# Eight w_ada buffers, other gates for the first w_in units, and h of chunks 2 and 3 without VectorE

## The edit

The ring for w_ada grows from 4 to 8 buffers, at places that later hold upad, xsh, and a slot for weights. The loads for blocks 4 to 7 go out in one row, after the first w_in unit has landed, and no longer between VectorE's groups. The first w_in unit is let in when chunk 0 of x has landed (before: the first half of chunk 1), the second when w_ada of block 6 has landed (before: block 5). The four memsets of upad move behind the second w_in unit. In `in_apply`, which writes h of chunks 2 and 3, blocks 2 and 6 leave VectorE: GpSimd writes blocks 1, 4 and 6, ScalarE the other five.

```diff
-        NWR = 4
-        wada = [f32ap(M + O_WADA + i * 8192, 2048) for i in range(NWR)]
-        B_wada = [[mbuf("wada%d_%d" % (i, h), O_WADA + i * 8192 + h * 4096, 4096) for h in range(2)] for i in range(NWR)]
+        NWR = 8
+        O_WR = [M + O_WADA + i * 8192 for i in range(4)] + [O_X, O_X + 8192, M + 53376, O_U]
+        wada = [f32ap(o, 2048) for o in O_WR]
+        B_wada = [[xbuf("wada%d_%d" % (i, h), O_WR[i] + h * 4096, 4096) for h in range(2)] for i in range(NWR)]
...
-        load_x(0, 1)
+        tok_x0 = load_x(0, 1)
...
-            for jj in range(4):
-                sch.op("pool", lambda e, jj=jj: e.memset(upad[:, jj * UW: jj * UW + 32], 0.0), writes=[B_upad0[jj]])
             crit_load(0)
             crit_load(1)
             tok_x1 = load_x(1, 0)
             load_x(1, 1)
             crit_load(2)
             crit_load(3)
-            sch.wait_tok("pool", tok_x1)
+            sch.wait_tok("pool", tok_x0)
             load_half(0, 0)
-            load_half(0, 1)
+            tok_w0 = load_half(0, 1)
+            sch.wait_tok("sp", tok_w0)
+            for k in range(4, KD):
+                tok = crit_load(k)
+                if k == 6:
+                    tok_c6 = tok
...
-                if k + NWR < KD:
-                    tok = crit_load(k + NWR)
-                    if k + NWR == KD - 3:
-                        tok_c5 = tok
...
-            sch.wait_tok("pool", tok_c5)
+            sch.wait_tok("pool", tok_c6)
             tok_w1 = load_half(1, 0)
             load_half(1, 1)
+            for jj in range(4):
+                sch.op("pool", lambda e, jj=jj: e.memset(upad[:, jj * UW: jj * UW + 32], 0.0), writes=[B_upad0[jj]])
...
                 for k in ks:
                     in_tmp(r, k)
-                    in_h(r, k, ("act", "pool", "dve", "act")[k % 4])
+                    in_h(r, k, "pool" if k in (1, 4, 6) else "act")
```

## What the kernel has to compute

```python
c_act = silu(c)                                        # (B, D), D = 1024
mod = c_act @ w_ada + b_ada                            # (B, 6 D)
sh1, sc1, gt1, sh2, sc2, gt2 = split(mod, 6)
h = modulate(rmsnorm(x, norm1_g), sh1, sc1)            # h = norm * (1 + sc1) + sh1, (B, 2048, D)
p = h @ w_in                                           # all branches start from p
conf_in, sc_in, gate_in = split(p, [1024, 2560])
u = (conf_in + b_glu); u = u_a * sigmoid(u_b)          # GLU, then a depthwise conv of width 31,
                                                       # layer norm, silu, conf_w_out -> y_a
y_b = (g_b * conv3(g_c * v)) @ sc_w_out
x = x + gt1 * ((ga * y_a + gb * y_b) @ w_o)
x = x + gt2 * swiglu(modulate(rmsnorm(x, norm2_g), sh2, sc2))
out = rmsnorm(x, final_g)
```

## Baseline

| | before |
|---|---|
| median of 3 runs | 949.17 us (949.03 to 969.27) |
| the profiled execution | 948.13 us, span 946.6 us on its slowest core |
| TensorE busy | 889.8 us, 94% of the span |
| VectorE, ScalarE, GpSimd busy | 473.3, 298.6, 24.3 us |
| chain that ended last | TensorE 86%, DMA 4%, ScalarE 3%, VectorE 2% |
| granted clock of TensorE, all cores | 0.975 to 0.989 |

### Its profile

How to read it: one execution, slowest core, us unless ns; L and a number is a source line. 1 busy time by engine, 2 the same in 40 slices (tenths; PEclk the granted TensorE clock), 3 DMA queues, 4 the chain that set the end, 5 groups by cost and what they waited for, 6 DMA issues and landing times.

```text
span 946.6 us, 12945 instructions; the slowest of 8 cores (944.1 to 946.6 us)
## 1 busy us (share of the span) xinstructions
PE 889.8 (94%) x4420; PEld 398.6 (42%) x4420; DVE 473.3 (50%) x708; ACT 298.6 (32%) x456; POOL 24.3 (3%) x52
## 2 busy tenths in 40 slices
PE   3599899999999999999989999999999999999992
PEld 0134344444444444444434444444444444444440
DVE  3846646666666566647651112562215522245585
ACT  3554765555422222226551111001110011100252
POOL 0000000000000000000000000000000000000000
PEclk9989999999999999999999999999999999999996
DMA  8984489341668736392602222251122212220057
GB/s 259 287 208 137 96 144 174 71 89 31 170 138 261 179 92 154 68 233 56 90 0 45 34 34 45 45 78 16 19 45 45 47 31 34 34 34 1 1 138 218
DMA packets 28001, 91.91 MB, mean 97 GB/s; under 512 B 3105, under 2 KB 11553, under 8 KB 23714
## 3 DMA queue, kind: packets, MB, share of 16 engines
q1 hardware_dynamic: 22754, 59.52, 22.0%
q0 software_dynamic: 5184, 31.57, 21.3%
HBM read 105.73 MB, written 8.39 MB: 121 GB/s over the span
## 4 chain that ended last, share of the span: by engine, by line
PE 86%; DMA 4%; ACT 3%; DVE 2%; issue 2%; SPq 1%; DVEq 0%; ACTq 0%
PE ps L347 81%; DMA arena<-wada 4%; PE ps L655 3%; ACT arena L326 2%; PE ps L468 2%; DVE arena L329 1%; ACT L326 1%; DVE arena L333 1%; SPq L416 1%; PE ps L440 0%; PE ps L592 0%; SPq L362 0%; DVE arena L457 0%; DVEq L70 0%; DVEq L139 0%
## 5 line engine op out<-in xcount | busy, mean ns | idle before, releaser
L347 PE MATMUL ps<-arena 128*128 128x512 bf16 (+1 forms) x3748 | 816.5, 380 | 10.8 <-ACT arena L326 4.3
L347 PEld LDWEIGHTS ps<-arena 128*128 128x128 bf16 (+1 forms) x3748 | 367.4, 98 | 457.0 <-issue 18.6
L329 DVE TENSOR_TENSOR arena<-ps,arena 128x512 bf16<-128x512 f32 (+1 forms) x156 | 107.5, 691 | 309.4 <-PE ps L347 227.6
L333 DVE SCALAR_TENSOR_TENSOR arena<-ps,arena 128x512 f32<-128x512 f32 (+1 forms) x208 | 155.7, 750 | 92.4 <-PE ps L347 77.2
L326 ACT ACTIVATE arena<-arena 128x512 bf16<-128x512 f32 (+2 forms) x196 | 121.3, 662 | 154.9 <-DVE arena L329 71.3
L326 ACT ACTIVATE arena<-ps 128x512 f32<-128x512 f32 x110 | 65.0, 594 | 298.9 <-PE ps L347 298.5
L326 ACT ACTIVATE arena<-ps,arena 128x512 f32<-128x512 f32 x124 | 81.6, 691 | 143.7 <-PE ps L347 117.2
L329 DVE TENSOR_TENSOR arena<-arena 128x512 f32<-128x512 f32 (+1 forms) x122 | 80.5, 679 | 27.9 <-ACT arena L326 14.9
L333 DVE SCALAR_TENSOR_TENSOR arena<-arena 128x512 f32<-128x512 f32 (+1 forms) x85 | 61.5, 737 | 22.4 <-ACT arena L326 17.7
L336 DVE SCALAR_TENSOR_TENSOR arena<-arena 128x1024 f32<-128x1024 f32 x48 | 58.2, 1221 | 8.6 <-DMA arena<-wada 7.4
L326 ACT ACT_TABLE_LOAD x26 | 33.4, 1283 | 40.3 <-PE ps L468 17.6
(11 more groups left out here) (16 smaller groups left out, 28.1 us busy)
## 6 DMA issues: line engine op xcount, KB each, us to landing
arena<-wada SPq DMA_DIRECT2D x48, 512.0 KB, 9.0
arena<-w POOLq DMA_DIRECT2D x21, 1024.0 KB, 10.3
arena<-arena SPq DMA_DIRECT2D x64, 130.0 KB, 2.8
arena<-xc SPq DMA_DIRECT2D x8, 1024.0 KB, 9.5
arena<-xc SPq DMA_DIRECT2D x4, 2048.0 KB, 17.8
outT<-arena SPq DMA_DIRECT2D x32, 256.0 KB, 4.0
arena<-wd POOLq DMA_DIRECT2D x8, 768.0 KB, 8.0
arena<-w POOLq DMA_DIRECT2D x6, 512.0 KB, 9.8
```

What stands on the lines that cost most here:

```text
L329: sch.op(eng, lambda e: e.tensor_tensor(out=out, in0=in0, in1=in1, op=op), reads=reads, writes=writes)
L333: sch.op("dve", lambda e: e.scalar_tensor_tensor(out=out, in0=in0, scalar=scalar, in1=in1, op0=op0, op1=op1), reads=reads, writes=writes)
L347: fns.append(lambda e, lt=lt, rh=rh, i=i: e.matmul(bank[b], lhsT=lt, rhs=rh, start=(i == 0), stop=(i == n - 1)))
```

## On the chip

Run time stayed within half a per cent, down by 0.3%.

The changed kernel takes 946.36 us (median of 9 runs) against 949.16 us before (median of 8); runs in which the cores of one die were slowed down at a lower granted clock are left out here and below. The ratio is 0.997, with a 95% interval from 0.996 to 0.998. The changed kernel is 2.8 us faster, less than half of the 6.2 us that were forecast.

What follows compares the result with a forecast made beforehand. The prediction took the DMA engines to bound the kernel up to 57 us. It summed 3 us from the loading and 3.2 us from chunks 2 and 3 to 6.2 us, giving 943 us, range 939 to 948 us.

Steps and rivals of the forecast that it cites:

- the new loading order: Start of the kernel: last w_ada load about 3 us earlier, last streamed step near 54.5 us; 3 us gained.
- the new sharing of h: Second part, chunks 2 and 3: VectorE loses two h tiles of 0.81 us in each chunk; 3.2 us gained.
- Up to 57 us the kernel is bound by the DMA engines.: Start to last streamed step: 46 us of transfers must land first; hardware queue 68.3% of 60 us, software queue 22.6%.
- The term of the sum: Loading up to the last streamed step: 3 us of the 6.2 us gain forecast.
- The strongest way to a slower kernel: Early first w_in unit delays chunk 1, DMA engines run dry, GpSimd takes back the gain of chunks 2 and 3: 951 us.
- the prediction's own sum: Transfers before the last stream step: x and w_ada 39 us, first w_in unit 6.8 us, 46 us in all.
- About 1.6 us of each of the two waits behind chunks 2 and 3 was to go.: TensorE's waits of 2.04 and 2.22 us behind these two stages: about 1.6 us less each, 3.2 us together.
- Behind that TensorE is near full, so gains carry to the end.: After chunks 2 and 3: TensorE has little idle time, so the 6.2 us saved reach the end of the kernel.

## Review

### Why the prediction was wrong

The prediction added two terms: 3 us from the new loading order and 3.2 us from the new sharing of h. The second came; the first did not, and the main cause is one gate. The changed kernel lets the first w_in unit in when chunk 0 has landed, some ten us earlier than before, and this takes DMA time from chunk 1 of x, which VectorE needs next. That costs more than the rest of the loading order brings. With that unit put back behind chunk 1, and all the rest of the change kept but for the wait of the later w_ada loads, the kernel took 941.94 us instead of 946.36 us; with the wait dropped and the early unit kept it took 946.18 us, so that the wait counts for nothing. With the gate right, the rest of the loading order gives 3.2 us (941.94 against 945.11 us with the new sharing of h alone), close to the 3 us that it was forecast. How much of that is the eight buffers, the loads in one row or the later gate of the second w_in unit was not tried.

- **"Up to 57 us the kernel is bound by the DMA engines."** It was so before, and as a statement on the DMA engines it stayed so: their share is 0.96 to 1.04 in every stretch of 5 us from 5 to 50 us on the slowest core, before and after. The step that failed is the one from there to TensorE: that the last streamed step comes earlier by as much as the last w_ada load. The load did come earlier, from 53.8 to 51.4 us on the mean of the cores (forecast: about 3 us). But the last group of VectorE went from 55.2 to 56.4 us and the first product with the second w_in unit from 59.4 to 61.5 us. The engines were full, so the earlier transfer was paid for by another one, above all the second half of chunk 1 (26.0 to 32.5 us). VectorE works in a fixed order, so it stood still for chunk 1's norm and then had 16 us of work left. Its end moved by 1.2 of the 2.1 us. TensorE, which had 40 of the 64 streamed products left when VectorE let it go on and ran them in one row, added the other 0.9 us.
- **The term of the sum.** The loading order was put at 3 us gained. Alone it measured a ratio of 1.0004 (0.9993 to 1.0014), nothing in the time, which is that of the slowest core, and a loss of 1.9 us on the mean span of the eight cores (947.1 against 945.2 us); beside the new sharing of h it costs 1.25 us (946.36 against 945.11 us without it).
- **The strongest way to a slower kernel** was said to be that the early w_in unit delays chunk 1 and that the w_ada loads, held back, let the DMA engines run dry. The first half of it happened, the second did not: up to 50 us they did not run dry, and the loss came by way of VectorE. The prediction saw the delay of chunk 1 and priced only its effect on the DMA engines. To price it on VectorE, the trace of before was enough: in its timeline chunk 1's norm came to VectorE at 33.80 us, with both halves of chunk 1 (5 us) and five groups of 2.3 us behind it, 16.5 us of work. Later by the 6.8 us that the prediction's own sum has for the first w_in unit, that is 33.8 + 6.8 + 16.5, or an estimated 57.1 us (measured: 57.56), past the 55.92 us at which VectorE ended before, however early the loads are.
- **About 1.6 us of each of the two waits behind chunks 2 and 3 was to go.** The sum, 3.2 us, is what the stage gave (3.3 us on the mean of the cores), but by other parts. The wait behind chunk 2 went from 2.04 to 1.21 us only, 0.83 us: GpSimd's first two tiles took 2.03 and 2.23 us, not 1.04 us, so that its third came last: it ended at 90.27 us, ScalarE's last tile at 89.95 us, and in the kernel with the gate put back the profile names GpSimd as the releaser of this wait. The wait behind chunk 3 gave 1.46 us, and TensorE's clock no longer fell behind these waits, which before it did on seven of the eight cores (core 0, 114 to 116 us: granted clock 0.50 before, 1.00 after). The two waits gave 2.3 us of the 3.3 us, and the clock was no part of the prediction, so that its sum came out is in part luck. Alone the sharing of h took the kernel to 945.11 us, a ratio of 0.9953 (0.9937 to 0.997).
- **"Behind that TensorE is near full, so gains carry to the end."** They did, as far as the traces show: on the mean of the cores the kernel with the gate put back saved 2.2 us up to the first product with the second w_in unit and 3.2 us from there to the end of the convolutions, and its span is 5.9 us shorter. Part of the difference between single traces lies later (the rest of the span is 1.7 us shorter after the change on the mean of the cores, 0.6 to 0.9 us in the four kernels of the experiments). Some 0.6 us of the 1.7 us is the clock after a wait near 495 us (below); about 1.1 us lies behind the last matmul, where the outputs are stored. Why these stores end earlier in one trace than in another was not tried.

The Trainium skill, "DMA: Bandwidth & Descriptors", section "Issuing engines are not separate DMA queues", states that transfers started by different engines run on the same 16 DMA engines and interleave. The traces agree: the unit issued from GpSimd at 14.08 us pushed chunk 1, issued from SP at 6.02 us, from 26.0 to 32.5 us.

### What to carry to other kernels

Where the DMA engines are full, moving a transfer forward is a decision on which other transfer goes back: ask who needs that one, and when, before counting the gain. An engine with a fixed order that waits early for late data does its work late, and a stage that ended on a load then ends on that engine's work and on what hangs on it, although every load that was aimed at is earlier. Test a change of several gates gate by gate: here one of them hid a gain of 3.2 us that the others had made (941.94 us with it put back, 945.11 us with none of the loading order).

### What the runs showed of the hardware

GpSimd's tile got slower through its neighbour. One `in_h` tile of 128x512 on GpSimd, as the instructions of that line have it (min/median/max in ns), in the kernel after and, under it, in the one with the loading order alone, where h is shared as before:

```profile
L458 POOL TENSOR_SCALAR arena<-arena x6: 763/2036/2239, 85.3 to 111.6; 128x512 bf16<-128x512 f32 x6
```

```profile
L458 POOL TENSOR_SCALAR arena<-arena x4: 992/1010/1014, 83.8 to 110.3; 128x512 bf16<-128x512 f32 x4
```

The 763 ns is the third tile, which runs when VectorE's row of multiplications is over; the other two run beside it and take 2.0 to 2.2 us. In the old sharing GpSimd took 1.0 us; VectorE did an h tile of its own (one input) for about half of that time. VectorE pays little: eight multiplications of 128x512 without GpSimd beside them, and eight with it (timeline of the kernel after):

```profile
21.72 4.90 DVE L330 TENSOR_TENSOR arena<-arena 128x512 f32<-128x512 f32 x8 [3.20 <-ACT arena L327]
...
83.72 5.32 DVE L330 TENSOR_TENSOR arena<-arena 128x512 f32<-128x512 f32 x8 [5.42 <-ACT arena L327]
```

The Trainium skill, "SBUF — State Buffer", section "Who interferes with whom", says that a VectorE instruction with two SBUF inputs contends with a GpSimd instruction that reads SBUF, and, section "Summary: rules for kernel authors", that the one to issue second is blocked until the first is done. The first agrees (0.76 against 2.0 to 2.2 us); the second only in part: a GpSimd tile that had started was drawn out over some three multiplications, and eight of these lost 0.42 us together, all of it in one of them (1.10 us instead of 0.68).

A wait of a few us can cost more than itself, and not on every core. Near 495 us TensorE waits 2.87 us on all cores. Stretches of 5 us of the kernel after, core 0 and then core 1 (busy time of PE, PEld, DVE, ACT, POOL, granted clock, DMA share, GB/s), and the matmuls that follow:

```profile
495.00:500.00 5.00, 2.85 (x7) 1.04 (x8) 1.89 (x4) 0.81 (x1) 0.00 (x0) 0.72 0.01 3
...
497.15 402.43 PE L348 MATMUL ps<-arena 128*128 128x512 bf16 x1856 [2.87 <-DVE arena L341]
```

```profile
495.00:500.00 5.00, 5.00 (x24) 2.29 (x25) 0.69 (x1) 0.60 (x1) 0.00 (x0) 1.00 0.01 3
...
494.96 400.75 PE L348 MATMUL ps<-arena 128*128 128x512 bf16 x1856 [2.87 <-DVE arena L341]
```

On core 0 the clock falls to the lower of its two levels (1.2 of 2.4 GHz; granted clock 0.50 from 498 to 500 us) after the wait and the same 1856 matmuls take 1.68 us more; on core 1 it stays. Seven of the eight cores show it in the trace before, four in the trace after. With one trace of each kernel, that the change had a part in this is not shown.
